# Pool mixer gate projections of groups 1 to 3 as seven block products instead of eight

### What is the reference?

```python
def rmsnorm(x, w):
    x32 = x.astype(jnp.float32)
    y = x32 * lax.rsqrt(jnp.mean(x32 * x32, axis=-1, keepdims=True) + EPS)
    return (y * w.astype(jnp.float32)).astype(x.dtype)

def pool_mixer(h, w_in, w_grp, scale, w_out):
    b_, L, _ = h.shape
    v, gate = jnp.split(h @ w_in, 2, axis=-1)
    v32 = v.astype(jnp.float32)
    cs = jnp.cumsum(v32, axis=1)
    t = jnp.arange(L)
    groups = []
    for g, w in enumerate(POOL_WINDOWS):          # 2, 4, 8, 16
        sl = slice(g * POOL_GROUP_DIM, (g + 1) * POOL_GROUP_DIM)
        c = cs[..., sl]
        c_shift = jnp.pad(c, ((0, 0), (w, 0), (0, 0)))[:, :L]
        cnt = jnp.minimum(t + 1, w).astype(jnp.float32)[None, :, None]
        groups.append((c - c_shift) / cnt - v32[..., sl])
    u = jnp.stack(groups, axis=2).astype(h.dtype)
    u = jnp.einsum('blgc,gcd->blgd', u, w_grp).reshape(b_, L, E_POOL) * scale
    return (u * jax.nn.silu(gate)) @ w_out
```

### Which lines change?

The gate units of groups 1, 2 and 3 are taken two at a time. Input channels, output channels and tokens are each halved, and the 2 x 2 by 2 x 2 block product is made of seven block products (each 128 output channels, 4 input tiles, 264 tokens: 12 matmuls) with sums of weight blocks, sums of x blocks and sums of results. GpSimd makes the four weight sums of each pair from the loaded piece; VectorE makes the four x sums once, in the gate units of group 0, and ScalarE and VectorE split them in high and low parts. For this x is normalised (`xw` is h times norm weight times `rstd`), and in the first two `grp` units of group 0 `xhi` and `xlo` are written anew from `xw`; from group 1 on ScalarE evicts `v` with a plain copy, where VectorE multiplied before. A pair has four pieces in the weight ring (the last of half size) instead of two, and its results are put together by VectorE (five adds) and ScalarE (two copies). The loop over two groups is written out; the stages behind the pool mixer only count their pieces anew. Cut to its core:

```diff
...
+PAIRED = ((1, "gate"), (2, "gate"), (3, "gate"))
+N_PAIRED = 2 * len(PAIRED)
+RING_MORE = 2 * N_PAIRED
...
+    units, r = [], 0
+    for G in range(NG):
+        for stage in ("v", "gate"):
+            paired = (G, stage) in PAIRED
+            for n in range(4):
+                units.append((G, stage, n, "pair" if paired else "k8", r, 0))
+                r += (4 * (n % 2)) if paired else 1
+        units += [(G, "grp", n, "k4", r + n // 2, n % 2) for n in range(4)]
+        units += [(G, "out", n, "k4", r + 2 + n // 2, n % 2) for n in range(8)]
+        r += 6
     return units
...
+def ring_a(units):
+    ring, freed, ends, pair = [], [], [], 0
+    for u, (G, stage, n, kind, r, half) in enumerate(units):
+        if kind == "pair":
+            if n % 2:
+                continue
+            ring += [("pair", len(ends), j, pair) for j in range(4)]
+            freed += [("pair", 5 * pair + 2), ("pair", 5 * pair + 4), ("unit", u + 1), ("unit", u + 2)]
+            pair += 1
+            ends.append(len(ring))
+        elif kind == "k8" or half == 0:
+            ring.append((kind, len(ends), r % 2, None))
+            freed.append(("unit", u + 1 if kind == "k8" else u + 2))
+            if r % 2:
+                ends.append(len(ring))
+    return ring + [("k8", len(ends) + q // 2, q % 2, None) for q in range(3)], freed, ends
...
+            shi = sb("shi", [P, 16, TH], F32R, where=in_a)
+            slo = sb("slo", [P, 15, TH], F32R, where=in_a)
...
+                xw = sb("xw", [P, KT, T], where=before_z)
...
+        t_sums = sqs[:, :, :].rearrange("p s t -> p (s t)")[:, 0:1024].rearrange("p (k n) -> p k n", k=4)
+        m_flat = xns[:, :, :].rearrange("p s t -> p (s t)")
+        m_one, m_two, m_four = (m_flat[:, TH * n:TH * n + TH] for n in range(3))
+        s_sums = vpads[:, :, META:META + T].rearrange("p s (h t) -> p s h t", h=2)
...
+        def ring_view(t):
+            kind, chunk, q, _ = A_RING[t]
+            slot = raw[chunk % RAW]
+            if kind != "pair":
+                return raw_view(kind, 2 * chunk + q)
+            if q == 1:
+                return t_sums
+            part = slot[:, 0:1024] if q == 0 else slot[:, 1024:2048]
+            part = part.rearrange("p (k n) -> p k n", k=4)
+            return part[:, :, 0:P] if q == 3 else part
+        def ring_piece(bufs, t):
+            kind, _, q, _ = A_RING[t]
+            if kind != "pair":
+                return piece(bufs, kind, t)
+            return piece(bufs, "k4", t)[:, :, 0:P] if q == 3 else piece(bufs, "k4", t)
+        def ring_hi(act, t):
+            kind, chunk, q, pair = A_RING[t]
+            act.wait_ge(raw_landed[chunk % RAW], 16 * (chunk // RAW + 1))
+            if kind == "pair" and q != 2:
+                act.wait_ge(t_step, 4 * pair + (2, 3, None, 4)[q])
+            what, count = A_FREED[t - PIECES]
+            if what == "pair":
+                act.wait_ge(prod_done, count)
+            else:
+                act.wait_ge(lin_done, UA + count)
+            act.activation(ring_piece(whi, t), ring_view(t), ACT.Copy).then_inc(hi_ready, 1)
+        def ring_lo(dve, t):
+            dve.wait_ge(hi_ready, PA + t + 1)
+            dve.tensor_tensor(ring_piece(wlo, t), ring_view(t), ring_piece(whi, t), ALU.subtract).then_inc(lo_ready, 1)
+        def s_high(j, k):
+            return shi[:, 4 * k + j, :]
+        def s_low(j, k):
+            return s_last[:, :] if (j, k) == (3, 3) else slo[:, 4 * k + j, :]
...
+            for t, (kind, chunk, q, pair) in enumerate(A_RING):
+                if kind != "pair" or q:
+                    continue
+                slot = raw[chunk % RAW]
+                upper = slot[:, 0:1024].rearrange("p (k n) -> p k n", k=4)
+                lower = slot[:, 1024:2048].rearrange("p (k n) -> p k n", k=4)
+                w11, w12, w21, w22 = upper[:, :, 0:P], upper[:, :, P:2 * P], lower[:, :, 0:P], lower[:, :, P:2 * P]
+                t2, t3 = t_sums[:, :, 0:P], t_sums[:, :, P:2 * P]
+                pool.wait_ge(raw_landed[chunk % RAW], 16 * (chunk // RAW + 1))
+                if pair:
+                    pool.wait_ge(t_step, 4 * pair)
+                pool.tensor_tensor(t3, w22, w12, ALU.subtract).then_inc(t_step, 1)
+                pool.wait_ge(t_step, 4 * pair + 1)
+                pool.tensor_tensor(w12, w12, w11, ALU.subtract).then_inc(t_step, 1)
+                pool.wait_ge(t_step, 4 * pair + 2)
+                pool.tensor_tensor(t2, w22, w12, ALU.subtract).then_inc(t_step, 1)
+                pool.wait_ge(t_step, 4 * pair + 3)
+                pool.wait_ge(lo_ready, PA + t + 3 + CREDIT)
+                pool.tensor_tensor(w21, w21, t2, ALU.subtract).then_inc(t_step, 1)
...
+            def product(bank, t, b, x_of, first):
+                whole = {} if first else {"skip_group_check": True}
+                hi, lo = piece(whi, "k4", t), piece(wlo, "k4", t)
+                cols = slice(P * b, P * b + P)
+                pe.wait_ge(lo_ready, PA + t + 1 + CREDIT)
+                for k in range(4):
+                    high, low = x_of(k)
+                    pe.matmul(bank, hi[:, k, cols], high, start=first and k == 0, stop=False, **whole)
+                    pe.matmul(bank, hi[:, k, cols], low, start=False, stop=False, **whole)
+                    mm = pe.matmul(bank, lo[:, k, cols], high, start=False, stop=k == 3, **whole)
+                return mm
+            def of_block(half, k0):
+                return lambda k: of_x(k0 + k, TH * half, TH)
+            def of_sum(j):
+                return lambda k: (s_high(j - 1, k), s_low(j - 1, k))
+            def drained(pair):
+                pe.wait_ge(m_copied, 2 * pair + 2)
+                pe.sem_inc(acc_done[0], 1)
+            def drained_last(pair):
+                pe.wait_ge(m_step, 5 * pair + 5)
+                pe.sem_inc(acc_done[1], 1)
+            def pair_unit(pair, u, r):
+                b0, b1, b2, b3 = (acc[n // 2][:, n % 2, 0:TH] for n in range(4))
+                after = A_PLAN[u - 1][3] == "pair"
+                if pair == 0:
+                    pe.wait_ge(sum_low, 4)
+                if after:
+                    drained(pair - 1)
+                pe.wait_ge(acc_done[0], UA // 2 + u // 2)
+                product(b0, r, 0, of_block(0, 0), True).then_inc(prod_done, 1)
+                if after:
+                    drained_last(pair - 1)
+                pe.wait_ge(acc_done[1], UA // 2 + u // 2)
+                product(b2, r, 1, of_sum(1), True).then_inc(prod_done, 1)
+                product(b1, r + 1, 0, of_sum(2), True).then_inc(prod_done, 1)
+                product(b3, r + 1, 1, of_sum(3), True).then_inc(prod_done, 1)
+                pe.wait_ge(m_copied, 2 * pair + 1)
+                product(b0, r + 2, 0, of_block(0, 4), False).then_inc(prod_done, 1)
+                pe.wait_ge(m_step, 5 * pair + 2)
+                product(b2, r + 2, 1, of_sum(4), False).then_inc(lin_done, 1)
+                pe.wait_ge(m_step, 5 * pair + 3)
+                product(b3, r + 3, 0, of_block(1, 4), False).then_inc(lin_done, 1)
...
+                if u and A_PLAN[u - 1][3] == "pair":
+                    drained(pair - 1)
+                    drained_last(pair - 1)
...
+            def sum_hi(k):
+                act.wait_ge(sum_step, 6 * k + 6)
+                act.activation(shi[:, 4 * k:4 * k + 4, :].rearrange("p (s h) t -> p s h t", s=2), s_sums,
+                               ACT.Copy).then_inc(sum_high, 1)
+            def xw_hi(k):
+                act.activation(xhi[:, k, :], xw[:, k, :], ACT.Copy).then_inc(xw_high, 1)
+            def gate_sigmoid(G, n):
+                if n >= 2:
+                    act.wait_ge(ga_ready, 4 * G + n - 1)
+                act.activation(sga[n % 2][:, :], ga[:, n, :], ACT.Sigmoid).then_inc(siga_ready, 1)
+            def pair_scalar(pair, G, n, u, r):
+                b0 = acc[0][:, 0, 0:TH]
+                act.wait_ge(prod_done, 5 * pair + 1)
+                act.activation(m_one, b0, ACT.Copy).then_inc(m_copied, 1)
+                if n == 0:
+                    u_hi(G, 3)
+                ring_hi(act, r + 3)
+                if n:
+                    act.wait_ge(m_copied, 2 * pair)
+                    act.wait_ge(m_step, 5 * pair)
+                    for x in range(2):
+                        gate_sigmoid(G, n - 2 + x)
+                ring_hi(act, r + 4)
+                ring_hi(act, r + 5)
+                act.wait_ge(prod_done, 5 * pair + 5)
+                act.activation(ga[:, n, 0:TH], b0, ACT.Copy).then_inc(m_copied, 1)
+                ring_hi(act, r + 6)
...
+                if stage == "grp" and n == 0:
+                    if G == 0:
+                        act.wait_ge(lin_done, UA + 8)
+                        sum_hi(3)
+                        for k in (0, 4, 1, 5):
+                            xw_hi(k)
+                    if (G, "gate") in PAIRED:
+                        act.wait_ge(m_copied, 2 * pair)
```

(177 more changed lines are left out.)

205 lines of the change are left out of this document (107 added, 98 removed).

### What does the profiler show before the change?

One profiled execution on the slowest core, in us unless ns is written; L12 is line 12 of the kernel. 1 busy time (PEld: TensorE's weight loads), 2 busy tenths in 40 slices (PEclk: granted clock), 3 DMA queues, 4 the chain that ended last, 5 costly groups with the idle time before them and its releaser, 6 DMA issues.

```text
span 1563.4 us, 31492 instructions
## 1 busy us (share of the span) xinstructions
PE 1551.3 (99%) x13079; PEld 1393.3 (89%) x13079; DVE 995.7 (64%) x1590; ACT 604.3 (39%) x1102; POOL 353.4 (23%) x333
## 2 busy tenths in 40 slices
PE   9999999999999999999999999999999999999998
PEld 9999999999989898899898898888888988888887
DVE  6665565774866578576776667567615785676346
ACT  5323132253354343434444445573112246551121
POOL 0000000020421123031331214334430043343510
PEclk9999999999999999999999999999999999999999
DMA  5323223223221322221222133222233332222331
GB/s 169 109 81 103 87 82 92 98 81 114 64 75 55 88 78 83 82 83 55 83 83 95 56 112 103 82 81 81 83 107 135 108 102 82 82 81 81 109 134 54
DMA packets 113725, 141.14 MB, mean 90 GB/s; under 512 B 3020, under 2 KB 90480, under 8 KB 113584
## 3 DMA queue, kind: packets, MB, share of 16 engines
q1 hardware_dynamic: 109872, 134.38, 27.0%
q10 hardware_dynamic: 3632, 4.53, 1.0%
q0 software_dynamic: 80, 0.20, 0.0%
HBM read 137.01 MB, written 2.10 MB: 89 GB/s over the span
## 4 chain that ended last, share of the span: by engine, by line
PE 99%; DVE 1%; issue 0%; ACT 0%; POOL 0%; ACTq 0%; POOLq 0%
PE acc L398 28%; PE acc L400 28%; PE acc L399 28%; PE aux L544 2%; PE aux L398 1%; PE aux L400 1%; PE aux L399 1%; PE aux L609 1%; PE aux L611 1%; PE aux L1329 1%; PE aux L1359 1%; PE aux L601 1%; PE aux L1348 1%; PE aux L1349 0%; PE aux L1383 0%; PE aux L621 0%
## 5 line engine op out<-in xcount | busy, mean ns | idle before, releaser
L398 PE MATMUL acc<-xhis,whi 128*128 128x264 f32 (+2 forms) x1848 | 611.9, 331 | 0.0
L400 PE MATMUL acc<-xhis,wlo 128*128 128x264 f32 (+2 forms) x1848 | 602.3, 326 | 0.0
L399 PE MATMUL acc<-xlos,whi 128*128 128x264 f32 (+2 forms) x1848 | 601.8, 326 | 0.0
L400 PEld LDWEIGHTS acc<-xhis,wlo 128*128 128x128 f32 x1848 | 347.9, 188 | 29.4
L398 PEld LDWEIGHTS acc<-xhis,whi 128*128 128x128 f32 x1848 | 348.0, 188 | 29.0 <-issue 0.8
L399 PEld LDWEIGHTS acc<-xlos,whi 128*128 128x128 f32 x1848 | 348.3, 188 | 26.6
L393 POOL TENSOR_TENSOR wlo<-raw,whi 128x1024 fp32r<-128x1024 f32 x84 | 207.8, 2475 | 376.9 <-DVE whi L2460 376.9
L389 ACT ACTIVATE whi<-raw 128x1024 fp32r<-128x1024 f32 x158 | 164.3, 1049 | 131.5 <-PE acc L400 119.4
L393 DVE TENSOR_TENSOR wlo<-raw,whi 128x1024 fp32r<-128x1024 f32 x81 | 99.8, 1236 | 36.9 <-ACT whi L389 36.8
L2157 DVE TENSOR_TENSOR wlo<-raw,whi 128x1024 fp32r<-128x1024 f32 x77 | 93.8, 1221 | 22.4 <-ACT whi L389 22.3
L2460 DVE CAST whi<-raw 128x1024 fp32r<-128x1024 f32 x84 | 66.7, 796 | 54.0 <-PE acc L400 53.8
(11 more groups left out here) (378 smaller groups left out, 2800.8 us busy)
## 6 DMA issues: line engine op xcount, KB each, us to landing
raw<-in_w_in SPq DMA_DIRECT2D x38, 1024.0 KB, 5.3
raw<-in_hgrn_w_in SPq DMA_DIRECT2D x32, 1024.0 KB, 5.7
raw<-in_pool_w_in SPq DMA_DIRECT2D x15, 1024.0 KB, 5.4
raw<-in_pool_w_out SPq DMA_DIRECT2D x8, 1024.0 KB, 5.0
raw<-in_hgrn_w_out SPq DMA_DIRECT2D x8, 1024.0 KB, 5.5
raw<-in_w_out SPq DMA_DIRECT2D x8, 1024.0 KB, 5.0
raw<-in_pool_w_grp SPq DMA_DIRECT2D x4, 1024.0 KB, 5.2
raw<-in_w_branch_attn SPq DMA_DIRECT2D x4, 1024.0 KB, 4.9
```

Source lines behind the costliest of these rows:

```text
L398: pe.matmul(dst, stat[0], mov[0], start=first, stop=False)
L399: pe.matmul(dst, stat[0], mov[1], start=False, stop=False)
L400: return pe.matmul(dst, stat[1], mov[0], start=False, stop=last)
```

### How fast was the old version?

| | |
|---|---|
| time, median of 3 runs | 1564.74 us (1564.35 to 1564.8) |
| span of the profiled execution (core 0) | 1563.4 us |
| PE busy | 1551.3 us (99%), 13079 matmuls |
| VectorE (DVE) busy | 995.7 us (64%) |
| ScalarE (ACT) busy | 604.3 us (39%) |
| GpSimd (POOL) busy | 353.4 us (23%) |
| chain that ended last | PE 99%, DVE 1% |
| granted TensorE clock | full in all 40 slices of the span |

### Faster or slower?

The kernel now needs 1.7% more time.

The changed kernel took 1592.03 us (median of 4 runs, 1589.59 to 1593.15) against 1564.55 us before: 27.5 us slower, a ratio of 1.0174 with a 95% interval of 1.016 to 1.0189. That is outside the range that was given (1564 to 1580), on the side that was forecast.

What follows compares the result with a forecast made beforehand. The prediction took TensorE to bound the pool mixer. From 1564.7 us it took 8.7 for dropped matmuls, added 15 for group 0 and 2.4 for pair ends: 1573.4, forecast as 1573 us, range 1564 to 1580.

Steps and rivals of the forecast that it cites:

- the side that was forecast: Whole kernel: slower by over 0.2%, chance 0.78; faster by over 0.2% had 0.09, within 0.2% had 0.13.
- Seven block products instead of eight: Gate pairs on TensorE: 84 matmuls instead of 96, six pairs drop 72 at 0.1206 us each, 8.7 us saved.
- The x sums add 21.5 us of work: VectorE in group 0: 21.5 us work plus waits, about 25 us, some 9 filled from idle time; group 0 costs about 15 us.
- The end of each second pair: Second pairs' ends: the next unit waits for an add behind two silus, about 0.8 us, three times, 2.4 us.
- The adds, ring pieces and weight sums: In the pairs: estimated to fit into 10.1 us, with no cost of their own in the forecast sum.
- No loss of clock: TensorE's clock: the prediction has no term for it, so the forecast sum includes no time for a falling clock.

### Why was the prediction wrong in size and right in direction?

**The main cause.** The changed kernel took 1592.0 us against 1564.6 because VectorE, which works its list in order, got the x sums of all later groups into the gate and grp units of group 0. TensorE could not go on without the accumulators and low parts behind them, and group 0 ended 16.4 us late. With the x sums made but all gate units left as they were before, the kernel took 1581.0 us against 1565.1. With VectorE's x sums cut to 16 of 264 or 528 columns and ScalarE's part left whole a kernel went from 1588.1 to 1573.4 us, and group 0 ended 2.2 us late instead of 16.6.

**The second cause, nearly as large.** GpSimd's weight sums cost the pairs 14.1 us, more than the 8.7 us that the seven products save. With the weight sums left out and all else kept the kernel took 1578.9 us instead of 1592.0. With GpSimd doing four operations of the same size for each pair at the same points, and nobody waiting for them, it took 1586.6 us. So 7.7 of the 13.1 us between them, good to some us only, are no wait for GpSimd's results: VectorE's operations grew longer beside it (1.72 and 2.06 us instead of 1.22 for a low part of 1024 elements), TensorE waited for the add behind them, and its clock fell behind two of these three waits. The other 5.4 us come with the waits for GpSimd's results. One of them is due to the order of GpSimd's list, in which the second pair's sums stand behind a fourth sum that waits for a low part: with the second pair's sums moved ahead the kernel took 1588.1 us, 3.9 less, although the moved sums then ran beside other operations of VectorE. How the 5.4 us divide further is not shown. The Trainium skill, "SBUF — State Buffer", section "SBUF: two separate sides", says that one pair of ports is shared by VectorE and GpSimd as an exclusive lock, held for a whole instruction, and that of VectorE's operations those in a 2-port mode and those with two inputs in SBUF (these only against a GpSimd operation that reads SBUF) need it. With that rule the trace agrees: beside GpSimd the low parts, with both inputs in SBUF, grew from 1.22 to as much as 2.06 us, and the adds that read an accumulator stayed at 0.42 us. That it is this lock and nothing else no run here shows.

Step by step:

- *Seven block products instead of eight save 0.1206 us for each of 72 matmuls, 8.7 us.* Held. Without the weight sums groups 1 to 3 took 241.1 us against 244.9 before: 3.8 us less, with 4.0 us of gaps still in them (three of 1.06 us, one of 0.86), and 0.9 us that no row explains.
- *The x sums add 21.5 us of work and 4 us of waits to VectorE in group 0, of which its idle time swallows 9, so its last low part moves back by about 15 us.* Held: the low part moved from 74.17 to 89.13 us, by 15.0 us. The last digit is luck, as these terms give 16.5 and not 15. By the start times of the changed kernel the added work took 21.8 us and the added waits 3.4, so idle time swallowed about 10. The group's end moved 16.4 us, as matmuls after the last wait still ran 0.22 us apart: the falling clock was no part of the sum.
- *The end of each second pair costs 0.8 us, three times 2.4 us.* Held: 0.9 us of waiting, three times 2.7 us.
- *The adds, ring pieces and weight sums fit into 10.1 us, the time of a pair's 84 matmuls.* This is the step that failed: an estimate without a working, which put the cost of the weight sums at nothing. They cost 14.1 us in the three groups; without them the kernel took 1578.9 us, which lies inside the range. The step left out that GpSimd's sums for the second pair stand behind a sum that waits for a low part at the end of the `v` stage, which made each second pair start 2.3 us late, and that the same operations of VectorE take up to twice as long beside GpSimd. In the kernel before GpSimd did nothing in this stage, so no row of it could show this. But a row right behind the pool mixer's last addition, where both engines worked, hinted at it: a low part took 2.34 us, where the 54 of the pool mixer took 1.22 in the mean (timelines of GpSimd and of VectorE in the kernel before):

```profile
342.78 1.37 POOL L991 TENSOR_TENSOR xns<-xns,sqs 128x528 f32<-128x528 f32 x1 [1.60 <-ACT sqs L1617]
```

```profile
342.89 2.34 DVE L393 TENSOR_TENSOR wlo<-raw,whi 128x1024 fp32r<-128x1024 f32 x1
```

- *No loss of clock.* It was not spoken of at all. In groups 1 to 3 some 36 matmuls ran at 0.22 us instead of 0.12 behind the waits, 3.6 us. The Trainium skill, "TensorE: Matmul & The Clock Gate", Part 1, says that the clock goes by how busy TensorE has been, at full rate when busy and at half when idle. With that rule the changed kernel's trace agrees: gaps of 4.8, 3.2 and 2.0 us in group 0 and of 2.4 us in the pairs came with matmuls at half pace, and those of 1.2 us at the pairs' ends did not. The length of a gap alone doesn't decide it: with the second pair's sums moved ahead a gap of 2.7 us in group 3 (to 310.2 us) cost no clock, and the granted clock read 1.00 all around it.

The sum as measured: 16.4 (group 0) - 8.7 (matmuls) + 14.1 (weight sums) + 4.9 (other gaps in groups 1 to 3) + 1.3 (later in the span) = 28.0 us, the difference of the two spans. The 4.9 us hold the 2.7 at the ends of the second pairs, for which 2.4 were forecast. The last 1.3 us are not explained. The direction came out right through group 0 alone; the range held one cause of two.

### What carries over to other kernels?

Saving matmuls pays only if what feeds them fits between them: here 8.7 us of TensorE were bought with some 25 us in VectorE's list at one place, where about 10 us of idle time could take it up. Count the other engine's idle time in that very stretch, less the waits in the middle of its list, and ask what stands behind the new work; that way of counting gave the loss in group 0 to within 2 us. An idle GpSimd is not free help for a busy VectorE: its operations cost least where VectorE reads accumulators (those kept their 0.42 us) or is idle, and a sum that can run early should not stand behind one that must wait. No run here tried a placement that avoids both.

### What did the runs show of the hardware?

- Beside GpSimd operations on SBUF, VectorE's operations with two SBUF inputs took 1.54 us instead of 0.70 (528 elements) and 1.72 to 2.06 instead of 1.22 (1024 elements), and GpSimd's grew too (1.04 to 1.90 us for 512 elements). The adds from an accumulator kept their 0.42 us. The loss stands in the trace as longer operations, not as idle time of VectorE, so a view of VectorE's waits doesn't show it.
- A matmul of 264 columns starts 0.12 us after the one before at full clock and 0.22 us at half. Behind a gap of 4.8 us 23 matmuls ran at half pace, behind one of 2.4 us in a pair 11 to 13; the same kernel without a gap over 1.2 us in the pairs (no weight sums) read a clock of 1.00 over groups 1 to 3. A gap of 2.7 us in another run cost no clock at all.
- The kernels whose clock fell scatter by 2.7 to 7.8 us over four runs each (1583.5 to 1591.4 us at the widest), and the one whose clock stayed full in spite of gaps up to 2.8 us (VectorE's x sums cut) by 0.5. The kernel before scattered by 0.5 to 4.3 us in four sets of runs, so a link with the clock is not shown.
